# Probabilities times values as one plain fp32 matmul in place of three fp32r passes

## The edit

`probs_T` and the values `v_wide` stay fp32; each of the 4 products of a unit is one fp32 matmul with the same shapes. ScalarE copies the turned probabilities and the values once (the values into two buffers in turn); VectorE's two subtractions per unit for the probabilities and one for the values are gone, and so are their semaphores. The order of the units and of all other work is the same.

```diff
-    probs_T_hi = at("probs_T_hi", 188, [P, 2, 4 * P], F32R)
+    v_wide = at("v_wide", 200, [P, 2, 2, 3, DH])
+    probs_T = at("probs_T", 188, [P, 2, 4 * P])
-    v_split = at("v_split", 200, [P, 2, 2, 3, DH], F32R)
-    probs_T_lo = at("probs_T_lo", 204, [P, 2, 4 * P], F32R)
...
             def times_v(u):
-
-                pe.wait_ge(v_split_done, u + 1)
+                pe.wait_ge(v_widened, u + 1)
+                if u == 0:
+                    pe.wait_ge(v_gap_zeroed, 1)
+                for s in range(2):
+                    pe.wait_ge(probs_T_ready, 2 * u + s + 1)
                 for cc in range(2):
                     cols = slice(cc * 256, (cc + 1) * 256)
                     for s in range(2):
-                        pe.wait_ge(probs_T_ready, 2 * u + s + 1)
-                        mm = three_passes(banks[2][:, cols],
-                                          [((v_split[:, 0, cc, s:s + 2, :].rearrange("p h d -> p (h d)"),
-                                             v_split[:, 1, cc, s:s + 2, :].rearrange("p h d -> p (h d)")),
-                                            (probs_T_hi[:, s, cols], probs_T_lo[:, s, cols]))], s == 0, s == 1)
+                        mm = pe.matmul(banks[2][:, cols], v_wide[:, u % 2, cc, s:s + 2, :].rearrange("p h d -> p (h d)"),
+                                       probs_T[:, s, cols], start=s == 0, stop=s == 1, skip_group_check=True)
                 mm.then_inc(pv_done, 1)
...
-                    act.activation(probs_T_hi[:, s, :], banks[2 + s][:, :], ACT.Copy).then_inc(probs_T_hi_done, 1)
-
-            def v_hi(u):
+                    act.activation(probs_T[:, s, :], banks[2 + s][:, :], ACT.Copy).then_inc(probs_T_ready, 1)
+
+            def widen_v(u):
...
-                else:
-                    act.wait_ge(pv_done, u)
-                act.activation(v_split[:, 0, :, 0:3:2, :],
+                elif u >= 2:
+                    act.wait_ge(pv_done, u - 1)
+                act.activation(v_wide[:, u % 2, :, 0:3:2, :],
...
-            def v_lo(u):
...
-                dve.tensor_tensor(v_split[:, 1, :, 0:3:2, :],
...
-            def take_probs(u):
-                for s in range(2):
-                    dve.wait_ge(probs_T_hi_done, 2 * u + s + 1)
-                    dve.tensor_tensor(probs_T_lo[:, s, :], banks[2 + s][:, :], probs_T_hi[:, s, :].bitcast(F32),
-                                      ALU.subtract).then_inc(probs_T_ready, 1)
```

More of the change, by code:

```diff
@@ L303, in trunk @@
         v_gap_zeroed = sem("v_gap_zeroed")
+        v_widened = sem("v_widened")
         scores_done = sem("scores_done")
@@ L310, in trunk @@
         probs_turned = sem("probs_turned")
-        probs_T_hi_done = sem("probs_T_hi_done")
         probs_T_ready = sem("probs_T_ready")
-        v_hi_done = sem("v_hi_done")
-        v_split_done = sem("v_split_done")
         pv_done = sem("pv_done")
@@ L582, in _ @@
             pool.memset(v_at[0:64, 0, :], 0.0).then_inc(v_zeroed, 1)
-            pool.memset(v_split[:, :, :, 1, :].bitcast(F32), 0.0).then_inc(v_gap_zeroed, 1)
+            pool.memset(v_wide[:, :, :, 1, :], 0.0).then_inc(v_gap_zeroed, 1)
             for b in range(32):
@@ L956, in plain_hi @@
                     if q and b < 2:
-                        act.wait_ge(v_split_done, 16)
+                        act.wait_ge(pv_done, 16)
                     elif q and b == 2:
@@ L1234, in v_hi @@
                     act.wait_ge(turned, TT)
-                else:
-                    act.wait_ge(pv_done, u)
-                act.activation(v_split[:, 0, :, 0:3:2, :],
+                elif u >= 2:
+                    act.wait_ge(pv_done, u - 1)
+                act.activation(v_wide[:, u % 2, :, 0:3:2, :],
                                v_at[:, 2 * t:2 * t + 2, i * P:(i + 1) * P].rearrange("p c (s d) -> p c s d", s=2), ACT.Copy
-                               ).then_inc(v_hi_done, 1)
+                               ).then_inc(v_widened, 1)
             def take_outputs(u):
@@ L1267, in _ @@
                 if u >= 1:
-                    v_hi(u - 1)
+                    widen_v(u - 1)
                 exps(u)
@@ L1289, in _ @@
             take_outputs(14)
-            v_hi(15)
+            widen_v(15)
             for t in range(4):
@@ L1831, in inverses @@
                     dve.reciprocal(soft_inv[:, b % 4, :], soft[:, SUM, b % 4, :]).then_inc(inv_done, 1)
-            def v_lo(u):
[L1834 to L1838, removed]
-                dve.tensor_tensor(v_split[:, 1, :, 0:3:2, :],
-                                  v_at[:, 2 * t:2 * t + 2, i * P:(i + 1) * P].rearrange("p c (s d) -> p c s d", s=2),
-                                  v_split[:, 0, :, 0:3:2, :].bitcast(F32), ALU.subtract).then_inc(v_split_done, 1)
-            def take_probs(u):
-                for s in range(2):
-                    dve.wait_ge(probs_T_hi_done, 2 * u + s + 1)
-                    dve.tensor_tensor(probs_T_lo[:, s, :], banks[2 + s][:, :], probs_T_hi[:, s, :].bitcast(F32),
-                                      ALU.subtract).then_inc(probs_T_ready, 1)
             def take_output(u):
@@ L1875, in _ @@
                 maxima(u)
-                if u >= 1:
-                    v_lo(u - 1)
                 if u % 4 == 0:
@@ L1881, in _ @@
                 inverses(u)
-                if u >= 1:
-                    take_probs(u - 1)
                 for n in SPLIT_AHEAD[u]:
@@ L1900, in _ @@
             take_output(14)
-            v_lo(15)
             add_o(1, 0)
@@ L1904, in _ @@
             rstd(N_FFN2, 4)
-            take_probs(15)
             lo_wo(10)
```

## What the kernel has to compute

```python
x = x + 0.5 * swiglu(rmsnorm(x, ffn1_norm), ffn1_w_gate, ffn1_w_up, ffn1_w_down)
x = x + sink_window_attention(rmsnorm(x, mix_norm), w_qkv, b_qkv, sinks, w_o, b_o)
x = x + 0.5 * swiglu(rmsnorm(x, ffn2_norm), ffn2_w_gate, ffn2_w_up, ffn2_w_down)
return rmsnorm(x, final_norm)

# sink_window_attention: 16 query heads, 4 key heads, head width 64, chunks of 64 tokens;
# each chunk sees its own and the previous chunk (128 keys)
scores = einsum('bcqkgd,bcskd->bckgqs', q, kb) / sqrt(64)
probs = softmax(concatenate([scores, sink], -1), -1)[..., :-1]
o = einsum('bckgqs,bcskd->bcqkgd', probs, vb)
return o @ w_o + b_o
```

## Baseline

| what | value |
|---|---|
| measured time, median of 3 | 1595.96 us |
| span of the profiled execution | 1594.2 us |
| TensorE matmul (PE) busy | 1573.1 us, 99% |
| TensorE weight load (PEld) busy | 1310.2 us, 82% |
| VectorE (DVE) busy | 1054.3 us, 66% |
| ScalarE (ACT) busy | 688.0 us, 43% |
| share of PE in the chain that ended last | 95% |
| granted TensorE clock | 0.999 of full speed |
| units of attention: first scores to last values product | 743.5 us to about 912.5 us |

### Its profile

The page is one execution under the profiler, slowest core; times in us unless marked ns, Lnnn a source line. Parts: engine busy times, 40 slices in busy tenths (PEclk is TensorE's granted clock), DMA queues, the critical chain, the costliest instruction groups (busy, mean ns, idle before and its releaser), DMA issues.

```text
span 1594.2 us, 21762 instructions
## 1 busy us (share of the span) xinstructions
PE 1573.1 (99%) x7432; PEld 1310.2 (82%) x7432; DVE 1054.3 (66%) x1811; ACT 688.0 (43%) x1422; POOL 58.9 (4%) x52
## 2 busy tenths in 40 slices
PE   6999999999999999999999999999999999999998
PEld 5888888888888888888888888888888888888886
DVE  7965556565468755953678777766555555497666
ACT  7433333333244444633566655433333333344454
POOL 0000000000000000050222100000000000000000
PEclk9999999999999999999999999999999999999999
DMA  5343222222485333443222422332333332874343
GB/s 175 112 138 120 99 99 99 99 99 99 152 329 186 112 95 97 126 102 83 53 55 66 161 91 80 112 119 99 99 111 115 114 111 73 299 244 137 94 133 119
DMA packets 157735, 195.59 MB, mean 123 GB/s; under 512 B 43617, under 2 KB 96993, under 8 KB 157665
## 3 DMA queue, kind: packets, MB, share of 16 engines
q1 hardware_dynamic: 157520, 194.42, 37.8%
q10 hardware_dynamic: 144, 0.26, 0.0%
HBM read 145.89 MB, written 48.76 MB: 122 GB/s over the span
## 4 chain that ended last, share of the span: by engine, by line
PE 95%; DVE 2%; DMA 1%; ACT 1%; issue 1%; SPq 0%; DVEq 0%; ACTq 0%
PE bank L601 92%; PE bank L822 1%; PE bank L836 1%; DMA stage_u<-in_ffn_w_up 1%; PE bank L631 1%; PE bank L750 0%; DVE hn L1390 0%; DVE raw L1506 0%; DMA a_raw<-hidden_forms 0%; ACT forms L939 0%; DVE slot L1454 0%; DVE forms L1427 0%; ACT x_res L945 0%; ACT slot L966 0%; DVE w L1362 0%
## 5 line engine op out<-in xcount | busy, mean ns | idle before, releaser
L601 PE MATMUL bank<-forms,slot 128*128 128x512 f32 x3744 | 852.1, 389 | 0.7 <-DVE forms L1427 0.3
L601 PEld LDWEIGHTS bank<-forms,slot 128*128 128x128 f32 x3744 | 701.8, 188 | 147.4 <-issue 1.4
L601 PE MATMUL bank<-b_ring,a_ring 128*128 128x512 f32 x1848 | 420.6, 389 | 0.1
L601 PEld LDWEIGHTS bank<-b_ring,a_ring 128*128 128x128 f32 x1848 | 346.5, 188 | 72.3 <-DVE b_ring L1558 0.5
L1002 ACT ACTIVATE buf<-bank 128x512 f32<-128x512 f32 x120 | 71.5, 598 | 333.9 <-PE bank L601 332.7
L1523 DVE TENSOR_TENSOR buf<-buf,bank 128x512 f32<-128x512 f32 x120 | 82.1, 686 | 181.9 <-PE bank L601 94.3
L1020 ACT ACTIVATE a_ring<-a_raw 128x512 fp32r<-128x512 f32 x154 | 97.0, 630 | 211.0 <-DMA a_raw<-hidden_forms 211.0
L1555 DVE TENSOR_TENSOR a_ring<-a_raw,a_ring 128x512 fp32r<-128x512 f32 x154 | 106.2, 689 | 108.8 <-ACT a_ring L1020 108.7
L601 PE MATMUL bank<-w,hT 128*128 128x512 f32 (+1 forms) x576 | 116.9, 358 | 0.6 <-DVE w L1362 0.6
L601 PE MATMUL bank<-hT,w 128*128 128x512 f32 x480 | 114.3, 394 | 0.0
L601 PEld LDWEIGHTS bank<-w,hT 128*128 128x128 f32 x576 | 93.6, 189 | 15.8 <-DVE w L1362 0.8
(11 more groups left out here) (126 smaller groups left out, 1177.8 us busy)
## 6 DMA issues: line engine op xcount, KB each, us to landing
a_raw<-hidden_forms SPq DMA_DIRECT2D x154, 256.0 KB, 2.7
hidden_forms<-buf SPq DMA_DIRECT2D x148, 256.0 KB, 2.1
stage_g<-in_ffn_w_gate SPq DMA_DIRECT2D x22, 1024.0 KB, 5.5
stage_u<-in_ffn_w_up SPq DMA_DIRECT2D x22, 1024.0 KB, 7.9
down_w<-in_ffn_w_down SPq DMA_DIRECT2D x16, 1024.0 KB, 9.0
x_res<-in_x SPq DMA_DIRECT2D x16, 512.0 KB, 8.2
stage_qkv<-in_attn_w_qkv SPq DMA_DIRECT2D x32, 256.0 KB, 3.7
stage_o<-in_attn_w_o SPq DMA_DIRECT2D x64, 128.0 KB, 2.9
```

The lines of the kernel that those rows point to most:

```text
L601: mm = pe.matmul(psum, lhs, rhs, start=(first and n == 0 and v == 0), stop=(last and n == len(parts) - 1 and v == 2), skip_group_check=True)
```

## On the chip

The kernel needs nearly the same time, 0.29% more.

The changed kernel took 1600.84 us (median of 7 runs, 1600.59 to 1601.32) against 1595.99 us (7 runs, 1595.87 to 1596.99) for the kernel before: 4.85 us more, a ratio of 1.0029 with a 95% interval of 1.0019 to 1.0040. The span of the profiled execution went from 1594.2 to 1598.7 us, by 4.5 us.

A forecast was written before the change was run, and what follows sets the result against it. TensorE was taken to bound the attention: sixteen passes (1.82 us) plus 0.08 make about 1.90 us per unit, 0.38 more, 6.1 us in 16 units, taken as 5.5 for fewer instructions: 1601.5 us, range 1589 to 1607.

The forecast's parts named there:

- The step that TensorE alone sets the pace there: Attention: TensorE's matmuls bound it, so VectorE's three lost subtractions per unit give back at most 0.59 us.
- Four passes instead of three: Values product: assumed that plain fp32 also takes low by low, four passes where the program had three.
- each of sixteen passes at 114 ns: Values product: a 256-column pass priced from the feed-forward's 512-column matmuls (228 ns each); sixteen take 1.82 us per unit.
- the 0.08 us that stood between the twelve passes and the scores: Per attention unit: time left beside twelve passes of 120 ns, added to 1.82 us for about 1.90 us.
- a guess at the worth of fewer instructions: Values product: four instructions instead of twelve may save a little, so 5.5 us was taken instead of 6.1.
- The rival that never stood: Values product at the scores' fp32 pace: 1.09 instead of 1.52 us, 6.9 us less, 1589.1 us; faster had chance 0.22.

## Review

### Why the prediction was right, and where it was not

**The outcome and its cause.** The forecast was 1601.5 us and slower; the kernel took 1600.84, 4.85 us more than before. The main cause is TensorE's time for the product of probabilities and values: one fp32 matmul of 256 columns takes 432 ns (two records of 216 ns) where three fp32r passes take 360 ns (three times 120). The four products of a unit of the attention take 1.82 instead of 1.52 us up to the scores behind them, 4.8 us in 16 units. TensorE's busy time grew by 4.7 us, from 1573.1 to 1577.8.

**The path.** The step that TensorE alone sets the pace there, so that VectorE's lost subtractions give nothing back, was right. With the subtractions taken out of the kernel before and its twelve passes kept (high parts in place of the low ones), VectorE was busy for 14.06 instead of 18.54 us in a window of 25 us, and the time was 1596.15 us against 1596.01, ratio 1.0000 [0.9991, 1.0010].

**Four passes instead of three.** This was an assumption, and the runs bear it out in time. With 128 instead of 256 columns a record of the fp32 matmul fell from 216 to 111 ns: each record spends 105 ns on 128 columns, where an fp32r pass spends 54 (228 ns with 512 columns and 120 with 256, so 0.42 ns per column), and there are two records to a matmul. That is the time of four passes. The Trainium skill, page "FP8 and Floating Point Precision", section "TensorE Precision Notes", gives true FP32 as four passes of high and low parts; this measurement agrees. What the passes compute no trace shows.

**The size.** The prediction priced each of sixteen passes at 114 ns, half of a 512-column matmul of the feed-forward, added the 0.08 us that stood between the twelve passes and the scores, and came to 1.90 us per unit, 6.1 us in all, which it cut to 5.5 by a guess at the worth of fewer instructions. The unit measured 1.82 us. The added 0.08 us were right: 0.09 us stand between the last record and the scores. The term that was too large is the pass: the eight records take 1.73 us, 108 ns for each of sixteen passes, which is 1.5 us less in 16 units. The guess went the right way and covered 0.6 us of it, but no row gave its size; that 5.5 lies so near to 4.85 is partly luck. The kernel before with an explicit fourth fp32r pass took 2.00 us per unit and 1603.29 us, 120 ns a pass, so four passes are 0.18 us dearer per unit as 16 separate fp32r instructions than as 8 fp32 records.

**One unit was hidden.** From the first values product to the first matmul of the second feed-forward the changed kernel took 4.63 us more (189.56 against 184.93). A unit's period grew by 0.31 us (9.39 against 9.08), so that is about fifteen units and not sixteen. The chain of work shows why: where the output projection begins, TensorE waits for VectorE's last split of its weights. The chain of the kernel before, start us, us, what:

```profile
824.54 0.75 DVE q_T L1766
825.29 2.28 DVE w L1362 x2
827.57 0.04 issue
827.61 3.02 PE bank L601 x12
```

and that of the changed kernel:

```profile
826.50 0.75 DVE q_T L1763
827.25 2.28 DVE w L1359 x2
829.53 0.04 issue
829.57 3.02 PE bank L598 x12
```

The wait stands in brackets in the timelines of PE, of the kernel before and then of the changed one:

```profile
827.61 3.02 PE L601 MATMUL bank<-w,hT 128*128 128x512 f32 x12 [0.59 <-DVE w L1362]
```

```profile
829.57 3.02 PE L598 MATMUL bank<-w,hT 128*128 128x512 f32 x12 [0.29 <-DVE w L1359]
```

VectorE's 3.03 us from the end of the last projection to the split weights are the same in both; TensorE meanwhile does one unit's products and the next scores. With 0.30 us more of its own work it waited 0.29 instead of 0.59 us. So one unit was paid out of a wait. With the subtractions taken out of the kernel before, that wait stayed at 0.6 us; so it was the longer product that ate it, not the freed VectorE. The whole profiled spans differ by 4.5 us; where the last 0.1 to 0.2 us went is open.

**The rival that never stood.** The prediction gave the faster side its best case from the scores: 16 fp32 matmuls in 1.09 us, 136 ns for a pair of 64-row matmuls, hence 1589.1 us. That was a misreading, and the section on the kernel before has it too: the scores' loops make 8 matmuls in all units but two, and the 16 are records. Run on 64 rows, the values product too left two records for each matmul and took no less time (1601.47 us). A pair of the scores therefore costs 272 ns for 128 columns, and one full-array fp32 matmul of 128 columns, counted in the same way up to the next group, 245 ns (0.98 us for four). Read rightly, the scores pointed to a slower kernel: in the kernel before, their sixteen records start two at a time, 0.11 us apart (807.88, 807.99, 808.10 and on), so a pair of matmuls takes 0.22 us. An estimate from that is 1.78 us for four products of 256 columns, with the 0.08 us before the scores 1.86, 0.34 us more per unit and 5.4 us in 16. The case that stood behind the 0.22 for a faster kernel rested on the error.

### What to carry to other kernels

Where TensorE is full, three fp32r passes of 256 columns (360 ns) beat one plain fp32 matmul (432 ns), and splitting on another engine costs nothing as long as nobody waits for it, as here (1596.15 us without VectorE's part of it, 1596.01 with); if the low by low part is wanted as well, plain fp32 is cheaper than four explicit passes (432 against 480 ns) and needs no splitting. Count an operation's instructions in the program's loops before dividing a time by the trace's records: one fp32 matmul is two records there. Tell the pace of a stream from what stands once at its end: 1.82 us for eight records looks like 228 ns each, but they start 216 ns apart.

### What the runs showed of the hardware that was not expected

An fp32 matmul leaves two records of weight load and matmul each, with 128 rows as with 64 (128 records for 64 matmuls in both), while a transpose of fp32 leaves one (128 for 128). The records of the matmul start 216 ns apart with 256 columns and 111 ns apart with 128, about 6 ns plus 0.82 ns per column; on 64 rows with 256 columns they start 215 ns apart too, from the second on. Two fp32 matmuls on the two halves of the rows run side by side: the scores, whose loop goes from one half to the other, start two records every 0.11 us, so a pair takes 0.22 us, as long as one matmul of 128 columns on all rows.

Matmuls on 64 rows let later ones begin among them: with the values product on the first 64 rows, a record of the scores started at 765.36 us, before the last record of the product at 765.57. On which rows that record ran the trace doesn't say. The values and scores together took 2.81 instead of 2.91 us in that unit, but the product began later by nearly as much: its first record came 0.32 instead of 0.23 us behind the projection's last, with TensorE's weight load idle for 0.35 us before it. The kernel was no faster.
